# Attention issued in turns of one or two units, its tail mixed with the output projection, and one weight load moved in a recurrent stage

**Profile.** The page is one execution under the profiler, slowest core; times in us unless marked ns, Lnnn a source line. Parts: engine busy times, 40 slices in busy tenths (PEclk is TensorE's granted clock), DMA queues, the critical chain, the costliest instruction groups (busy, mean ns, idle before and its releaser), DMA issues.

```text
span 2071.5 us, 37260 instructions
## 1 busy us (share of the span) xinstructions
PE 1958.1 (95%) x15616; PEld 1846.7 (89%) x15616; DVE 1013.8 (49%) x1820; ACT 760.6 (37%) x1332; POOL 166.6 (8%) x167
## 2 busy tenths in 40 slices
PE   4999888999998899999999999998999999999996
PEld 4999777787876899999999999996679999999996
DVE  7835367667763457332233245175755633233334
ACT  5844345444543134221122233235853322112221
POOL 0000233122230000000000000003310000000000
PEclk9999989899998899999999999999999999999998
DMA  4111000000001222212221122336521221221121
GB/s 174 62 61 50 10 2 15 15 15 15 14 14 54 98 82 64 79 67 77 82 82 61 60 88 83 119 116 251 191 102 62 82 72 56 77 102 62 67 64 64
DMA packets 30325, 150.70 MB, mean 73 GB/s; under 512 B 4784, under 2 KB 7600, under 8 KB 17872
## 3 DMA queue, kind: packets, MB, share of 16 engines
q1 hardware_dynamic: 30160, 148.32, 20.6%
HBM read 137.84 MB, written 10.47 MB: 72 GB/s over the span
## 4 chain that ended last, share of the span: by engine, by line
PE 85%; DVE 8%; issue 3%; ACT 2%; DMA 1%; SPq 0%; POOL 0%; DVEq 0%; ACTq 0%; POOLq 0%
PE ps L654 20%; PE ps L656 20%; PE ps L655 20%; PE ps L1472 3%; PE ps L746 2%; PE ps L748 2%; PE ps L747 2%; PE ps L1457 1%; DVE gram L1956 1%; PE ps L1434 1%; PE ps L2152 1%; PE ps L1390 1%; PE ps L2172 1%; PE ps L1503 1%; PE ps L1396 1%
## 5 line engine op out<-in xcount | busy, mean ns | idle before, releaser
L654 PE MATMUL ps<-x_hi,w_hi 128*128 128x320 f32 x2192 | 682.9, 312 | 25.2 <-DVE x_lo L804 16.1
L656 PE MATMUL ps<-x_hi,w_lo 128*128 128x320 f32 x2192 | 679.9, 310 | 0.0
L655 PE MATMUL ps<-x_lo,w_hi 128*128 128x320 f32 x2064 | 638.9, 310 | 0.0
L649 DVE TENSOR_TENSOR w_lo<-raw,w_hi 128x2048 fp32r<-128x2048 f32 (+3 forms) x109 | 227.4, 2086 | 484.7 <-ACT w_hi L642 484.6
L654 PEld LDWEIGHTS ps<-x_hi,w_hi 128*128 128x128 f32 x2192 | 415.1, 189 | 28.5 <-issue 23.8
L656 PEld LDWEIGHTS ps<-x_hi,w_lo 128*128 128x128 f32 x2192 | 415.0, 189 | 0.0
L655 PEld LDWEIGHTS ps<-x_lo,w_hi 128*128 128x128 f32 x2064 | 389.7, 189 | 0.2
L642 ACT ACTIVATE w_hi<-raw 128x2048 fp32r<-128x2048 f32 (+3 forms) x109 | 190.0, 1744 | 504.6 <-PE ps L656 499.5
L654 PE MATMUL ps<-hid_hi,w_hi 128*128 128x320 f32 x704 | 217.4, 309 | 0.0
L655 PE MATMUL ps<-hid_lo,w_hi 128*128 128x320 f32 x704 | 217.4, 309 | 0.0
L656 PE MATMUL ps<-hid_hi,w_lo 128*128 128x320 f32 x704 | 217.4, 309 | 0.0
(11 more groups left out here) (265 smaller groups left out, 2833.1 us busy)
## 6 DMA issues: line engine op xcount, KB each, us to landing
raw<-in_w_gate SPq DMA_DIRECT2D x22, 1024.0 KB, 4.8
raw<-in_w_up SPq DMA_DIRECT2D x22, 1024.0 KB, 4.8
raw<-in_w_down SPq DMA_DIRECT2D x16, 768.0 KB, 4.3
raw<-in_w_down SPq DMA_DIRECT2D x16, 640.0 KB, 3.9
raw<-in_w_kv SPq DMA_DIRECT2D x8, 1024.0 KB, 4.8
past_k<-in_past_k SPq DMA_DIRECT2D x8, 1024.0 KB, 7.0
past_v<-in_past_v SPq DMA_DIRECT2D x8, 1024.0 KB, 4.9
raw<-in_w_r SPq DMA_DIRECT2D x4, 1024.0 KB, 6.9
```

The lines of the kernel that those rows point to most:

```text
L649: dve.tensor_tensor(w_lo[:, slot, 0:n], raw[:, slot, 0:n], w_hi[:, slot, 0:n].bitcast(F32), SUB) \
L654: pe.matmul(out, w, x, start=start, stop=False)
L655: pe.matmul(out, w, xl, start=False, stop=False)
L656: return pe.matmul(out, wl, x, start=False, stop=stop)
```

**Starting point.**

| What | Value |
| --- | --- |
| time, median of 3 runs | 2075.43 us (2066.83 to 2082.31) |
| the profiled execution's own time, and its span | 2073.25 us, 2071.5 us |
| mean granted PE clock | 0.972 of full speed |
| PE busy, share of the span | 1958.1 us, 95% |
| DVE busy | 1013.8 us, 49% |
| ACT busy | 760.6 us, 37% |
| POOL busy | 166.6 us, 8% |
| chain that ended last, by engine | PE 85%, DVE 8%, issue 3%, ACT 2%, DMA 1% |

**Task.**

```python
def fox_attention(xn, k_all, v_all, c_all, P, w_q, w_o):
    q = (xn @ w_q).reshape(B, T, H_B, HEAD_B)
    for qs in range(0, T, QBLK):                   # blocks of 128 queries
        s = jnp.einsum('bqhd,bkhd->bhqk', q[:, qs:qe], k_all[:, :n_k]).astype(F32) * SCALE
        s = s + cq[..., None] - ck[:, :, None, :]  # sums of log forget gates
        s = jnp.where(k_pos[None, :] <= q_pos[:, None], s, -jnp.inf)
        p = jax.nn.softmax(s, axis=-1)
        outs.append(jnp.einsum('bhqk,bkhd->bqhd', p.astype(v_all.dtype), v_all[:, :n_k]))
    return jnp.concatenate(outs, axis=1).reshape(B, T, D_B) @ w_o
# in the recurrent layer: out = (yn * g) @ w_o
# width 1024, 16 heads of 64 in either layer, float32
```

**Modification.** In the attention the units are grouped into turns: a prompt unit with 512 keys, one with 384, the two sample units together, and the prompt units with 256 and 128 keys together. That makes 32 turns. In each turn PE takes the scores of turn j, the products of turn j-3, the transposes of turn j-2 and the transposed sample outputs of turn j-4. ACT copies the outputs of j-3, then the transposes of j-2, and only then takes the exponentials of turn j. Before, ACT copied transposes, took exponentials and copied outputs in that order. Paired units share PSUM banks. Input tiles 0 and 1 of the first chunk of the output projection are split by ACT within the last turns, and PE takes their 24 matmuls in turn NTURNS + 1; the other six tiles of that chunk follow behind the loop.

In the last round of the recurrence, SP issues the load of the output weights ahead of the store of the prompt state, with a wait for an earlier product; ACT makes `w_hi` of it one slot later and behind the split of that slot's input tile; and DVE takes `dve_normed` behind the state steps of slot 8.

```diff
-    KINDS = {0: "ppspsp", NF - 1: "spsppp"}
+    TURN_KINDS = [(("p", 3),), (("p", 2),), (("s", 0), ("s", 1)), (("p", 1), ("p", 0))]
+    LAST_KINDS = [TURN_KINDS[2], TURN_KINDS[0], TURN_KINDS[1], TURN_KINDS[3]]
...
+    for j in range(NTURNS + 5):
+        for i in turn(j):
+            if score_col(i):
+                take_beside(("score", i), ("score", i - 1))
+            else:
+                take(("score", i), j % 2 * 2 + (UNITS[i][2] if is_sample(i) else 0), 1 if is_sample(i) else 2)
...
+        for i in turn(j - 2):
+            take(("prob", i), *prob_banks(i))
...
 # act_rec
-            if i == NF - 1 and k == SLOTS - 4:
+            if i == NF - 1 and k >= SLOTS - 5:
+                act_x_hi(act, "o", k - (SLOTS - 5), r_t[:, k - (SLOTS - 5), :], emptied_at("zg", k - (SLOTS - 5)))
+            if i == NF - 1 and k == SLOTS - 3:
                 filled(act, ("s_state", NF - 2, 1))
                 make_hi(act, C_O)
-            if i == NF - 1 and k >= SLOTS - 5:
-                act_x_hi(act, "o", k - (SLOTS - 5), r_t[:, k - (SLOTS - 5), :], emptied_at("zg", k - (SLOTS - 5)))
...
 # dve_rec
-                elif k == 8:
-                    dve_normed(dve, i - 2)
             if tile_of(i - 1):
                 dve_states(dve, i - 1, k, chain)
+            if tile_of(i - 2) and k == 8:
+                dve_normed(dve, i - 2)
...
 # pe_fox
-        for i in range(NU + 6):
-            if i < NU:
+        for j in range(NTURNS + 5):
+            for i in turn(j):
                 pe_scores(pe, i)
-            if 3 <= i < NU + 3:
-                pe_prob_t(pe, i - 3)
-            if 4 <= i < NU + 4:
-                pe_out(pe, i - 4)
...
+            for i in turn(j - 3):
+                pe_out(pe, i)
+            for i in turn(j - 2):
+                pe_prob_t(pe, i)
+            for i in o_t_of(j - 4):
...
+            if j == NTURNS + 1:
+                pe_part(pe, C_OB, "ob", range(2), range(4))
+        pe_part(pe, C_OB, "ob", range(2, NF), range(4))
...
 # act_fox, behind the copies of outputs and transposes and the exponentials of the turn
+            if j in (NTURNS, NTURNS + 1):
+                emptied(act, ("o_t", LAST_SAMPLE))
+                for f in range(2 * (j - NTURNS), 2 * (j - NTURNS) + 2):
+                    act_x_hi(act, "ob", f, query_t[:, f, :], emptied_at("out_p", f))
+        for f in range(4, NF):
             act_x_hi(act, "ob", f, query_t[:, f, :], emptied_at("out_p", f))
...
 # SP
+                if f == NF - 1:
+                    filled(sp, ("u", f - 1, NPT - 1))
+                    load_chunk(sp, C_O)
                 if f:
                     emptied(sp, ("state", f - 1, NPT - 1))
                     store_state_p(sp, f - 1)
-                if f == NF - 1:
-                    load_chunk(sp, C_O)
...
 # PE program
-            for c in range(C_OB, C_OB + 4):
+            for c in range(C_OB + 1, C_OB + 4):
                 pe_features(pe, c, "ob")
```

More of the change, by code:

```diff
@@ L517, in build @@
         lin_plan(c)
-    KINDS = {0: "ppspsp", NF - 1: "spsppp"}
-    UNITS = []
+    TURN_KINDS = [(("p", 3),), (("p", 2),), (("s", 0), ("s", 1)), (("p", 1), ("p", 0))]
+    LAST_KINDS = [TURN_KINDS[2], TURN_KINDS[0], TURN_KINDS[1], TURN_KINDS[3]]
+    UNITS, TURNS = [], []
     for g in range(NF):
-        left = {"p": iter(range(NPT - 1, -1, -1)), "s": iter(range(2))}
-        UNITS += [(kind, g, next(left[kind])) for kind in KINDS.get(g, "pspspp")]
-    NU = len(UNITS)
+        for kinds in LAST_KINDS if g == NF - 1 else TURN_KINDS:
+            TURNS.append(range(len(UNITS), len(UNITS) + len(kinds)))
+            UNITS += [(kind, g, n) for kind, n in kinds]
+    NU, NTURNS = len(UNITS), len(TURNS)
     unit = {u: i for i, u in enumerate(UNITS)}
@@ L537, in out_key, with turn, score_col, o_t_of @@
         return ("out_s", a, n) if kind == "s" else ("out_p", a)
-    def o_t_at(i):
-        return i - 6 if 6 <= i < NU + 6 and is_sample(i - 6) else None
+    def turn(j):
+        return TURNS[j] if 0 <= j < NTURNS else ()
+    def score_col(i):
+        kind, _, n = UNITS[i]
+        return 2 * P if kind == "p" and n == 0 else 0
+    def o_t_of(j):
+        return [i for i in turn(j) if is_sample(i)]
+    def take_beside(key, first):
+        bank = place[first][0]
+        place[key] = (bank, uses[bank], [])
+        uses[bank] += 1
+        for b in range(8):
+            if owner[b] == (bank, uses[bank] - 1):
+                owner[b] = (bank, uses[bank])
     def prob_banks(i):
         kind, _, n = UNITS[i]
-        return (4, 2) if kind == "p" and n >= 2 else (5 if kind == "p" and n == 1 else 4, 1)
-    for i in range(NU + 6):
-        if i < NU:
-            take(("score", i), i % 2 * 2, 1 if is_sample(i) else 2)
-        if 3 <= i < NU + 3:
[L552 to L556, removed]
+        return (4, 2) if kind == "p" and n >= 2 else (4 + n, 1)
+    for j in range(NTURNS + 5):
[5 more added lines that the diff above has]
+        for i in turn(j - 3):
+            if is_sample(i) and UNITS[i][2]:
+                take_beside(out_key(i), out_key(i - 1))
+            elif out_key(i) not in place:
+                take(out_key(i), 7 if is_sample(i) else 6)
+        for i in turn(j - 2):
+            take(("prob", i), *prob_banks(i))
+        for i in o_t_of(j - 4):
+            if UNITS[i][2]:
+                take_beside(("o_t", i), ("o_t", i - 1))
+            else:
+                take(("o_t", i), 7)
     for c in range(C_OB, C_OB + 4):
@@ L2112, in pe_fox @@
             pe_features(pe, c, "q")
-        for i in range(NU + 6):
-            if i < NU:
+        for j in range(NTURNS + 5):
+            for i in turn(j):
                 pe_scores(pe, i)
-            if 3 <= i < NU + 3:
-                pe_prob_t(pe, i - 3)
-            if 4 <= i < NU + 4:
-                pe_out(pe, i - 4)
[L2120 to L2123, removed]
+            for i in turn(j - 3):
+                pe_out(pe, i)
+            for i in turn(j - 2):
+                pe_prob_t(pe, i)
+            for i in o_t_of(j - 4):
+                key, n = ("o_t", i), UNITS[i][2]
+                emptied(pe, out_key(i))
                 bank = claim(pe, key)
-                fill(pe.transpose(ps[:, bank, 0:P], o_tok[:, UNITS[j][2], :], ident), key)
+                fill(pe.transpose(ps[:, bank, (2 + n) * P:(3 + n) * P], o_tok[:, n, :], ident), key)
+            if j == NTURNS + 1:
+                pe_part(pe, C_OB, "ob", range(2), range(4))
+        pe_part(pe, C_OB, "ob", range(2, NF), range(4))
     def pe_scores(pe, i):
@@ L2137, in pe_scores @@
         else:
+            at = slice(score_col(i), score_col(i) + (n + 1) * P)
             keys = (n + 1) * P
@@ L2140, in pe_scores @@
                 rows = slice(hh * HD, (hh + 1) * HD)
-                mm = pe.matmul(ps[:, bank + hh, 0:keys], query_t[rows, a, n * P:(n + 1) * P], key_t[rows, a, 0:keys], start=True, stop=True)
+                mm = pe.matmul(ps[:, bank + hh, at], query_t[rows, a, n * P:(n + 1) * P], key_t[rows, a, 0:keys], start=True, stop=True)
         fill(mm, ("score", i))
@@ L2165, in pe_out @@
                     v = past_v[:, a % 2, b, f * P:(f + 1) * P] if b < 2 else v_tok[:, SAMPLE, f * P:(f + 1) * P]
-                    mm = pe.matmul(ps[32 * f4:32 * f4 + 32, bank, 0:P], prob_t[:, i % 2, 0, b * P + 32 * f4:b * P + 32 * f4 + 32], v,
+                    mm = pe.matmul(ps[32 * f4:32 * f4 + 32, bank, n * P:(n + 1) * P], prob_t[:, i % 2, 0, b * P + 32 * f4:b * P + 32 * f4 + 32], v,
                                    start=b == 0, stop=b == 2)
@@ L2208, in act_fox @@
                 act.activation(log_l[:, :], log_u[:, :], ACT.Ln).then_inc(S("f_ln_made"), 1)
[L2209 to L2212, removed]
+        for j in range(NTURNS + 5):
+            for i in turn(j - 3):
+                kind, a, n = UNITS[i]
+                if kind == "s":
+                    key = out_key(i)
+                    bank = filled(act, key)
+                    if n == 0:
+                        filled(act, out_key(i + 1))
+                    act.wait_ge(S("prob_made"), i + 1)
+                    read(act.activation(o_tok[:, n, :], ps[:, bank, n * P:(n + 1) * P], ACT.Copy, scale=row_inv[:, i % 6, 0:1]), key)
+                elif n == 0:
+                    key = out_key(i)
+                    bank = filled(act, key)
+                    read(act.activation(query_t[:, a, 0:TP], ps[:, bank, :], ACT.Copy), key)
+            for i in turn(j - 2):
+                n, key = unit_keys(i), ("prob", i)
@@ L2213, in act_fox @@
                 bank = filled(act, key)
[L2214 to L2217, removed]
+                if i >= 2:
+                    act.wait_ge(*out_done(i - 2))
+                heads = 1 if is_sample(i) else 2
+                made = ps[:, bank:bank + heads, 0:n] if prob_banks(i)[1] == 2 else \
                     ps[:, bank, 0:heads * n].rearrange("p (h n) -> p h n", h=heads)
```

(43 more changed lines are left out.)

**Predicted.** PE was taken to bound the kernel in both changed places. Recurrence end 6.5, steady attention 2.5, first two groups 1 and seam 2.5 summed to about 12.5 us less: 2063 us, range 2052 to 2073.

**Effect.** Run time went down by 1.3%.

The changed kernel took 2048.80 us (median of 4 runs, 2040.83 to 2050.28) against 2075.04 us of before on the same chip: a ratio of 0.9867 with a 95% interval of 0.9822 to 0.9912, so 27.6 us less by the ratio. The profiled execution took 2049.81 us with a span of 2048.0 us at a mean granted clock of 0.976, 23.5 us shorter than the span of before.

The account below looks back on a forecast made before the run.

Parts of the forecast that it names:

- one step: Both places changed: PE bounds the kernel, so only its idle time and lower-clock time following it can be won.
- the first two groups: Start of the attention: PE idles 4.2 and 2.6 us, but DMA share is 0.92 and 0.66; 1 us counted.
- End of the recurrence: 655 to 665 us: earlier load and later copy of the output weights win 6 to 7 us.
- The idle term: End of the recurrence, 655 to 660 us: most of PE's 4.6 us of idle should be removed.
- Steady attention: Attention's steady stretch, PE busy 52.53 of 54 us: turns win 1.5 us, perhaps 1 to 2 more inside matmuls.
- This second step: First two attention groups: past keys and values still come at the same rate, so only 1 us is counted.
- The seam: Attention to output projection, PE works 0.53 of 3 us: two tiles mixed in ahead, 24 matmuls, fill about 2.5 us.
- The way to the other side: Attention: transposes wait for ACT's copy, 2 us in each of 8 groups, longer fill; near 2082 us.

**Why the prediction fell short.**

The prediction was 12.5 us less, 2063 us with a range of 2052 to 2073; the measured time is 2048.8 us, 27.6 us less by the ratio. The main cause of the measured outcome is two halves of like size. With the edits of the recurrence alone the kernel was 14.7 us faster (9.5 to 20): ACT's copy of the output weights and DVE's normalization no longer stand ahead of work that PE waits for. With the edits of the attention alone it was 11.0 us faster (7 to 15): issued in turns, the same matmuls take PE less busy time, and PE waits less at the start. The prediction had 6.5 us for the first half and 6 for the second.

It set out from one step, that PE bounds the kernel and only its idle time, and time at a lowered clock, can be won. What it held fixed by that moved. The largest misses are the first two groups of the attention (a group is six units: four blocks of prompt queries of two heads and two sample units; there are eight groups), put at 1 us and measured at 5.8; the moved normalization, put at nothing and measured at 4.1; and the four groups behind the first two, called steady here, put at 2.5 and measured at 4.2.

**End of the recurrence: right mechanism, too small.** The prediction priced a stall at 6 to 7 us: ACT waiting at the head of its list for the load of the output weights, with PE idle for 4.6 us and then at half clock, worth 1.5 to 3 us. The mechanism is right: 5.05 us of wait and 1.91 us of copy stood ahead of `inv_f`, an input that PE needed, and the stretch around it (from ACT's `u_tok` to DVE's `u_pre`) went from 27.64 to 19.72 us, 7.9 us. The idle term was too small: it was read from 5 us of the trace, but PE's wait for `inv_f` lasted 6.82 us, through the load, the copy and what followed it on ACT, and it is gone; the part behind that wait became only 1.1 us shorter. The prediction put the gain down to an earlier load and a later copy together. With the load put back and only the copy late the stretch is still 19.72 us, although ACT then waits 2.26 us; with the load early and the copy in its old place it is 22.66 us. So the earlier load alone wins 5.0 us, the later copy alone all of the 7.9, and beside the later copy the load adds nothing.

**A term that was missing.** The diff moves DVE's 0.82 us normalization behind the state update in every round, and the prediction gave it no price. Alone it made the kernel 4.1 us faster (1.7 to 6.6). PE's longest wait for the state fell from 2.3 to 1.5 us; how this comes to 4.1 us isn't shown, since in the single trace of that kernel the waits for the state in all were 6.1 us against 5.1. The 7.9 and 4.1 us make 12.0 of the 14.7 us that the recurrence gave; the rest lies within the intervals and isn't settled. The rounds of the recurrence before the last took from 360 to 379 us in the traces of this case, with half-clock stretches in different places, so no single pair of traces decides a few us there.

**Steady attention: the step that failed.** The prediction said that the matmuls are the same and took PE's busy time, 52.53 of 54 us, as nearly all fixed: 1.5 us of idle could be won, and 1 us more of waiting inside the modelled matmuls. The measured gain is 4.2 us in four groups, and in the three of them that took the same 12.67 us it is 1.02 us each, nearly all of it busy time: 13.23 us a group before, 12.23 after, with the same instructions and nearly the same idle time (0.46 and 0.44). The turns put units of one kind (scores, transposes or products) behind each other, so PE starts 13 runs of like work in a group and not 20. When only PE's issue order inside the turns was changed back to about 20 runs, its busy time rose to 13.14 us a group: 0.13 us for each run. (Its idle time rose as well, by 0.82 us, so that the group took 14.40 us.) The Trainium skill warns of this reading (Perfetto Trace Analysis, Identifying the Most-Contended Engine): matmul busy time is not a good measure of how close TensorE is to its limit, and the rate of arithmetic and the busy share of weight loads are to be used instead. This case's trace agrees: PE's busy share stayed at 97%, while the weight loads' share rose from 61% (33.36 of 54.76 us) to 68% (25.67 of 38.02), and was 58% with the runs split.

**The first two groups** were put at 1 us, because the DMA engines were 92% busy there and the past keys and values would come no faster. This second step failed by the most: they took 32.8 us in place of 38.6, and the data did come faster, with the DMA share at 98% in place of 92% and 369 GB/s in place of 348 in the first of them. About half of the 5.8 us is PE's busy time, 29.3 us in place of 32.2, and half its idle time, 3.5 in place of 6.4. Among the waits that are gone are 2.9 us for ACT's copies of transposes:

```profile
PE ps L2152 <- ACT prob_t L2219: 2.9, 3, 1.6
```

Which part of the change removed them wasn't isolated. Changing back PE's order gave 3.3 us of the 5.8 back, and changing back ACT's order 4.2 us.

**The seam**, the passage from the attention to the output projection, was put at 2.5 us, for filling PE's wait there with 24 matmuls of the projection. Mixing them in is worth 1.8 us: without it the seam takes 28.46 us, with it 26.69. But the kernel before took 27.0: the turns by themselves end more slowly, PE still waits 1.35, 1.20, 0.68 and 0.85 us there with the mixing, and 0.3 us remains.

**The way to the other side** was that coarser turns make PE wait some 2 us a group, its transposes for ACT's copy of the turn before. A wait of that size is real, on another path, and the change itself prevents it. With ACT's exponentials put back ahead of its copies of finished outputs PE was idle 2.03 us a group, a group at full clock took 14.26 us, and the one run 2065.3 us; most of the wait was that of PE's products for ACT's copy of the finished prompt outputs (6.4 us in four groups), not that of the transposes. Copying ahead of the exponentials is thus what makes the turns pay; the saving in the steady groups is PE's shorter work. The prediction named a danger of the right size without pricing the reordering that meets it.

**What to carry to other kernels.**

Where PE alternates among short matmuls of different kinds and tile shapes, put units of one kind behind each other and count the starts of runs, not only the matmuls; a busy share of 97% doesn't say that nothing can be saved. Where an engine takes its list in order, move what waits for a transfer behind what the bottleneck needs, before trying to make the transfer sooner: here the first alone won 7.9 us, the second alone 5.0. Price every moved line of a diff, small ones too: a move of 0.8 us in a loop of eight rounds won 4.1 us, a third of all that was predicted.

**What the hardware showed that was not expected.**

Each further run of like matmuls that PE starts in the attention costs about 0.13 us of busy time. A group has 20 runs before and 13 after: (13.23 - 12.23) / 7 = 0.14 us between the two kernels, and (13.14 - 12.23) / 7 = 0.13 us when PE's order alone was changed back to 20 runs. The runs differ in tile shape (128x128 for transposes, 64x128 for prompt scores, 128x64 for prompt outputs, 128x32 for samples). Counted by changes of shape, the groups of these three kernels have 20, 12 and 18, which gives 0.125 and 0.15 us for one; these runs don't tell the two counts apart. The Trainium skill (TensorEngine Tiling (Array Packing), Key Properties) states that a change of tiling mode drains TensorE. The traces agree with that in direction, with 13.23 us at 20 changes and 12.23 at 12; the page gives no price to hold beside the 0.13 us. The other surprise is the spread of the recurrence: with the same code there, ACT's copy `u_tok` of the last round came at 648.14 us in the changed kernel and at 637.45 us with the recurrence edits alone, after ACT's first `bonus` copy, in the first round, at 272.72 and 269.81 us.
